# Order of TensorE's work in the opening of a hybrid decoder layer: both growing units' products ahead of the next modulation

## What was changed

- The seven loads of small vectors (`rows`) are issued by ScalarE's queue at the start of its program, and not by SyncE behind the first pair of `w_ada`. TensorE turns them ahead of the first transposes of `x`, and VectorE copies them out before its first pair sums.
- `first_h` writes the high part straight from the source, and after it scales the source a second time into `h_tmp`. Before, the high part was copied from `h_tmp`. `low_h` now also waits for `h_tmp`.
- `modulated(0)` moves into pair 1, behind its first step; `low_h(0)` moves from behind the second to behind the fourth step of pair 1.
- TensorE's order is now modulation j, (j,0), (j,1) for each j. The ten transposes whose result nothing reads are gone.

```diff
+        def whole_h(eng, k):
+
+            if 2 <= k < 6:
+                eng.wait_ge(h_tmp_done, k - 1)
+            else:
+                evacuated(eng, ("xT", 0, k))
...
@@ SyncE @@
-            rows(vec_rows, B_ADA, b_ada.rearrange("l (k p) -> (l k) p", p=P), 48)
...
-            rows(conv_rows, 66, conv_b.rearrange("l (k p) -> (l k) p", p=P), 22)
             first_shares(0)
@@ GpSimd; the same line in VectorE's low_h @@
                 pool.wait_ge(h_hi_done, k + 1)
+                whole_h(pool, k)
@@ ScalarE @@
+            def rows(dst, r0, src, n):
+                act.dma_start(dst[r0:r0 + n, :], src).then_inc(vec_in, 16)
+
+            rows(vec_rows, B_ADA, b_ada.rearrange("l (k p) -> (l k) p", p=P), 48)
...
+            rows(conv_rows, 66, conv_b.rearrange("l (k p) -> (l k) p", p=P), 22)
             b = ready(act, "cT")
...
+                    src = x_turned[:, k - 2, :] if 2 <= k < 6 else ready(act, ("xT", 0, k))[:, :]
                     if 2 <= k < 6:
                         evacuated(act, ("xT", 0, k))
-                        act.activation(h_part(k), x_turned[:, k - 2, :], ACT.Identity, scale=a1[:, k:k + 1],
-                                       bias=mod[:, k:k + 1]).then_inc(h_tmp_done, 1)
-                        act.wait_ge(h_tmp_done, k - 1)
+
+                    def scaled(dst):
+                        return act.activation(dst, src, ACT.Identity, scale=a1[:, k:k + 1], bias=mod[:, k:k + 1])
+
+                    scaled(h_hi[:, k, :]).then_inc(h_hi_done, 1)
+                    if 2 <= k < 6:
+                        scaled(h_part(k)).then_inc(h_tmp_done, 1)
                     else:
-                        b = ready(act, ("xT", 0, k))
-                        release(act.activation(h_part(k), b[:, :], ACT.Identity, scale=a1[:, k:k + 1],
-                                               bias=mod[:, k:k + 1]), ("xT", 0, k))
-                        evacuated(act, ("xT", 0, k))
-                    act.activation(h_hi[:, k, :], h_part(k), ACT.Copy).then_inc(h_hi_done, 1)
+                        release(scaled(h_part(k)), ("xT", 0, k))
@@ TensorE @@
-            for k in range(2):
-                transposed_x(k)
             vector_rows()
-            for k in (2, 3):
+            for k in range(4):
                 transposed_x(k)
             for j in range(KT // 2):
                 first_modulation(j)
-                if j:
-                    growing_products(j - 1, 1)
                 if j == 0:
                     for k in (4, 5):
                         transposed_x(k)
-                    b = claim(pe, ("g", 0, 0))
-                    for i in range(10):
-                        transpose(b[:, 0:P], xn_in[:, 0, 0:P])
                 growing_products(j, 0)
                 if j == 0:
                     for k in (6, 7):
                         transposed_x(k)
-            growing_products(KT // 2 - 1, 1)
+                growing_products(j, 1)
@@ VectorE, in pair_sums @@
-                    if j == 1 and k == 1:
+                    if j and k == (0 if j == 1 else 1):
+                        modulated(j - 1)
+                    if j == 1 and k == 3:
                         low_h(0)
-                    if j > 1 and k == 1:
-                        modulated(j - 1)
@@ VectorE, ahead of the pair sums: the copies of vec stood behind pair 0 @@
+            b = ready(dve, "vec")
+            link(dve.tensor_copy(vec[:, :], b[:, 0:N_VEC]))
...
             dve.wait_ge(rstd_done, 1)
...
             for j in range(KT // 2):
                 pair_sums(j)
-                if j == 0:
-                    b = ready(dve, "vec")
...
-                    modulated(0)
             modulated(KT // 2 - 1)
```

More of the change, by code:

```diff
@@ L556, in _ @@
         def _(sp):
-            def rows(dst, r0, src, n):
-                sp.dma_start(dst[r0:r0 + n, :], src).then_inc(vec_in, 16)
             def load_unit(u, src, slot):
@@ L888, in unit_high @@
                 high_part(u % 2, 16 * (u // 2 + 1))
+            def rows(dst, r0, src, n):
+                act.dma_start(dst[r0:r0 + n, :], src).then_inc(vec_in, 16)
+            rows(vec_rows, B_ADA, b_ada.rearrange("l (k p) -> (l k) p", p=P), 48)
+            rows(vec_rows, G_MIX, g_norm_mix.rearrange("l (k p) -> (l k) p", p=P), 8)
+            rows(vec_rows, G_FFN, g_norm_ffn.rearrange("l (k p) -> (l k) p", p=P), 8)
+            rows(vec_rows, G_HG, g_hg_norm.rearrange("l h p -> (l h) p"), 4)
+            rows(vec_rows, LB, lb_logits.rearrange("l (k p) -> (l k) p", p=P), 8)
+            rows(conv_rows, 0, conv_w.rearrange("l j (k p) -> (l j k) p", p=P), 66)
+            rows(conv_rows, 66, conv_b.rearrange("l (k p) -> (l k) p", p=P), 22)
             b = ready(act, "cT")
@@ L1792, in low_h @@
                 dve.wait_ge(h_hi_done, k + 1)
+                whole_h(dve, k)
                 tt(h_lo[:, k, :], h_part(k), h_hi[:, k, :].bitcast(F32), ALU.subtract).then_inc(h_lo_done[k], 1)
@@ L1799, in low_h2 @@
                    ALU.subtract).then_inc(h2_lo_done[half][0], 1)
+            b = ready(dve, "vec")
+            link(dve.tensor_copy(vec[:, :], b[:, 0:N_VEC]))
+            release(dve.tensor_copy(convc[:, :], b[:, N_VEC:N_VEC + 88]), "vec")
+            link(stt(weighted_bias[:, :], vec[:, B_ADA + KT:B_ADA + 2 * KT], 1.0, vec[:, G_MIX:G_MIX + KT], ALU.add,
+                     ALU.mult))
+            tt(lbd[:, :], vec[:, LB:LB + 4], vec[:, LB + 4:LB + 8], ALU.subtract).then_inc(lbd_done, 1)
             dve.wait_ge(rstd_done, 1)
```

## What the kernel has to compute

```python
mod = jax.nn.silu(c) @ w_ada[l] + b_ada[l]
sh1, sc1, gt1, sh2, sc2, gt2 = [m[:, None, :] for m in jnp.split(mod, N_MOD, axis=-1)]

h = rms_norm(x, g_norm_mix[l]) * (1.0 + sc1) + sh1
proj = h @ w_in[l]                  # 512x1024 by 1024x(IN_COLS)
...                                 # mixers, out projection
h2 = rms_norm(x, g_norm_ffn[l]) * (1.0 + sc2) + sh2
...                                 # channel sub-layer
return rms_norm(x, g_final)
```

## The kernel as it stood

| what | value |
| --- | --- |
| median of 3 runs | 921.41 us (921.31 to 921.88) |
| the profiled execution: time, span | 921.4 us, 919.7 us |
| PE busy | 892.9 us, 97% |
| DVE busy | 584.1 us, 64% |
| ACT busy | 393.5 us, 43% |
| POOL busy | 443.3 us, 48% |
| moved by DMA | 129.94 MB, mean 141 GB/s |

### Its profile

One profiled execution on the slowest core, in us unless ns is written; L12 is line 12 of the kernel. 1 busy time (PEld: TensorE's weight loads), 2 busy tenths in 40 slices (PEclk: granted clock), 3 DMA queues, 4 the chain that ended last, 5 costly groups with the idle time before them and its releaser, 6 DMA issues.

```text
span 919.7 us, 11800 instructions
## 1 busy us (share of the span) xinstructions
PE 892.9 (97%) x4388; PEld 753.8 (82%) x4388; DVE 584.1 (64%) x833; ACT 393.5 (43%) x518; POOL 443.3 (48%) x374
## 2 busy tenths in 40 slices
PE   3999999999999999999999999999999999999996
PEld 2788898988988888888888888888888888888884
DVE  4746668684568979976634526554444445576997
ACT  5534435252425233353322336544444444443534
POOL 2689535353424423445544445865555665541005
PEclk9999999999999999999999999999999999999998
DMA  9942221212253858344535233244344333445552
GB/s 313 285 138 92 92 92 46 92 46 92 74 185 109 260 163 276 125 138 127 183 128 199 73 119 110 92 138 137 137 137 137 119 115 131 137 148 188 202 175 100
DMA packets 99208, 129.94 MB, mean 141 GB/s; under 512 B 2718, under 2 KB 84826, under 8 KB 99166
## 3 DMA queue, kind: packets, MB, share of 16 engines
q1 hardware_dynamic: 99166, 129.37, 42.8%
HBM read 127.23 MB, written 2.13 MB: 141 GB/s over the span
## 4 chain that ended last, share of the span: by engine, by line
PE 42%; issue 30%; POOL 21%; DVE 4%; DMA 1%; ACT 1%; POOLq 0%; SPq 0%; DVEq 0%; ACTq 0%
PE bank L1264 42%; POOL w_lo L779 19%; DVE bank L1774 1%; DVE sl_lo L2306 1%; DMA x_in<-in_x_dram 1%; POOL xg L846 1%; DMA sl_raw<-in_w_down_dram 0%; DVE sl_raw L2299 0%; POOL masks L716 0%; POOL masks L753 0%; DVE xn_ffn L2176 0%; ACT w_hi L875 0%; DVE mix_lo L2314 0%; DVE h_tmp2a L1830 0%; POOL rstd L856 0%
## 5 line engine op out<-in xcount | busy, mean ns | idle before, releaser
L779 POOL TENSOR_TENSOR w_lo<-w_raw,w_hi 128x512 fp32r<-128x512 f32 x248 | 359.8, 1481 | 348.6 <-ACT w_hi L875 344.1
L1264 PE MATMUL bank<-h_hi,w_hi 128*128 128x512 f32 (+1 forms) x880 | 340.3, 390 | 0.7 <-ACT h_hi L910 0.6
L1264 PE MATMUL bank<-h_lo,w_hi 128*128 128x512 f32 (+1 forms) x880 | 337.2, 386 | 0.1
L1264 PE MATMUL bank<-h_hi,w_lo 128*128 128x512 f32 (+1 forms) x880 | 261.4, 386 | 0.0
L1264 PEld LDWEIGHTS bank<-h_hi,w_hi 128*128 128x128 f32 x880 | 165.5, 189 | 34.0 <-issue 0.9
L1264 PEld LDWEIGHTS bank<-h_hi,w_lo 128*128 128x128 f32 x880 | 165.7, 188 | 33.4
L1264 PEld LDWEIGHTS bank<-h_lo,w_hi 128*128 128x128 f32 x880 | 165.4, 188 | 33.2 <-POOL h_lo L760 0.7
L875 ACT ACTIVATE w_hi<-w_raw 128x2048 fp32r<-128x2048 f32 x61 | 116.7, 1913 | 170.9 <-PE bank L1264 167.3
L1264 PE MATMUL bank<-sl_hi,mix_hi 128*128 128x512 f32 x110 | 42.9, 390 | 0.1
L1264 PE MATMUL bank<-sl_hi,mix_lo 128*128 128x512 f32 x110 | 42.8, 389 | 0.0
L1264 PE MATMUL bank<-sl_lo,mix_hi 128*128 128x512 f32 x110 | 42.8, 389 | 0.0
(11 more groups left out here) (288 smaller groups left out, 1385.9 us busy)
## 6 DMA issues: line engine op xcount, KB each, us to landing
w_raw<-in_w_in_dram SPq DMA_DIRECT2D x32, 1024.0 KB, 5.2
w_raw<-in_w_up_dram SPq DMA_DIRECT2D x22, 1024.0 KB, 5.1
ada<-in_w_ada_dram SPq DMA_DIRECT2D x16, 1024.0 KB, 5.3
dn_raw<-in_w_down_dram SPq DMA_DIRECT2D x11, 1024.0 KB, 4.9
sl_raw<-in_w_down_dram SPq DMA_DIRECT2D x22, 512.0 KB, 3.9
ada<-in_w_ada_dram SPq DMA_DIRECT2D x16, 512.0 KB, 8.6
w_raw<-in_w_out_dram SPq DMA_DIRECT2D x4, 1024.0 KB, 5.0
sl_raw<-in_w_down_dram SPq DMA_DIRECT2D x11, 256.0 KB, 4.3
```

The source lines that it names most:

```text
L779: ins = pool.tensor_tensor(wlo[slot][:, cols], raw[slot][:, cols], whi[slot][:, cols].bitcast(F32), ALU.subtract)
L1264: return pe.matmul(o, lhsT, rhs, start=start, stop=stop, **kw)
```

## On the chip

Change in run time: +1.1%.

The changed kernel takes 930.99 us (median of 4 runs, 930.74 to 931.68), the kernel before beside it 921.36 us (921.09 to 921.88). The ratio is 1.011 with a 95% interval of 1.0098 to 1.0122: it is slower by 9.6 us. The forecast was 926.5 us, with a range up to 930.5 us.

A forecast was written before the change was run, and what follows sets the result against it. TensorE, never resting once the growing products start, was taken to bound the kernel: their end 4.8 us later, near 57.0 us, plus 0.3 us for the clock, gave 926.5 us, range 923.3 to 930.5.

The forecast's parts named there:

- Where the change acts: Opening on TensorE: the end moves by whatever moves the growing products' end, from near 52.2 to near 57.0 us, 4.8 us later.
- The lost cover: After each modulation, nothing covers the VectorE step and 0.78 us scaling to the first high part: about 1.4 us PE to PE.
- The 1.2 us more for the low part: Low part after a second scaling and 1.29 us on GpSimd; four matmuls cover 0.9 us, about 1.2 us more idle.
- The clock: Gaps in the opening may bring back the 0.71 clock, which before cost about 1.7 us once; 0.3 us added.
- Modulation 1: Transposes and block (0,1) now stand before modulation 1: at about 30.8 us, where it ran at 28.64 us.
- the ten turns: Ten filler turns taken out of TensorE's opening; they stood in idle time, and no time was counted for them.
- The length of a pair: Three pairs each take 1.0 us modulation, 2.5 idle and 5.6 products, a little less in the last: 26.3 us.
- The other parts of the change: Early vector rows and directly written high part give about 0.6 us a pair, already counted in the terms.
- The way to a gain: VectorE's sums set the pace, TensorE catches up by modulation 3, products end at 51.5 us: 920.7 us; chance of faster 0.06.

## Looking back

### Why the prediction was wrong: the side was right, the half clock was sized at 0.3 us

**Main cause.** TensorE's new order makes the kernel 9.6 us slower, 930.99 us where it was 921.36. The order alone, put into the kernel before, gave 931.02 us; the order of before, put back into the changed kernel, gave 920.55 us. With both units' products ahead of the next modulation, none are left to cover the way from that modulation over VectorE and ScalarE to the first high part. TensorE idles about 1.5 us in each of three pairs, 4.6 us in all, and in this kernel the half clock, 1.2 GHz, follows each time.

**Where the change acts: right.** The forecast said that the end moves by what the end of the growing products moves, the products of the first two units of `w_in` in the opening. They ended 9.0 us later (the first reader of the second unit at 61.23 us for 52.22 us), the span grew by 9.3 us. The forecast had 4.8 us for this step.

**The lost cover: right in kind.** About 1.4 us from modulation to first high part was forecast; the trace shows waits of 1.57, 1.57 and 1.47 us. The 1.2 us more for the low part did not show, only 0.3 us in all: the high parts' matmuls ran at half clock and hid it. With the idle time filled by matmuls the clock stayed up and the wait came out, at 0.87 us in two pairs and 0.21 us in the last.

**The clock: the step that failed.** The term that failed is the half clock: "I add 0.3 us for more of it" took it as one event that might grow a little. It fell in every pair of the changed kernel instead: the granted clock was 0.50 from about 34.2 to 37.5 us in pair 1, and again in pairs 2 and 3, where the kernel before had one such stretch in all. From its first product to the next modulation a pair took 7.3, 7.5 and 7.3 us, where the forecast had 5.6 us of products; of these 5.3 us, 0.3 us are a wait for a low part, so the half clock cost about 5 us. Part of it is no loss, as it hid low waits that the forecast had counted, 1.2 us a pair and less in the last. A run with the ten filler turns back and the idle times filled with matmuls by zero measured what is left: the granted clock stayed at 1.00, and the kernel took 927.35 us, 3.2 to 3.6 us less, net of the low waits that came out. With the turns alone put back it took 930.89 us, so the filled idle times did it. That is most of the 4.5 us by which the forecast fell short. The price of one stretch stood in the trace of before, 1.7 us, and so did an idle time of 1.20 us ahead of it; the new order makes three idle times that are longer. The Trainium skill says, on the page "TensorE: Matmul & The Clock Gate", Part 1, that the slow state is the default and activity releases it, and gives 426.7 ns from start to start for 512 columns there; this trace agrees, with two matmuls in 0.85 us (56.36 to 57.21 us) at a granted clock of 0.50.

**Modulation 1: forecast too early.** 30.8 us was forecast, 31.69 us measured. The forecast put the ten turns at nothing, since they stood in idle time. Without them the first block started slow, at 23.03 us, with about a microsecond for two matmuls, and was done by about 28 us. With the turns back modulation 1 came at 30.73 us, as forecast; with the old order and no turns it came at 29.61 us, a microsecond later than in the kernel before. But in neither case did the final time change. With the old order the half clock ahead of modulation 1 came in place of that behind it, and modulation 3 was no later than before. In the new order, with the turns back, a longer stretch at half clock in pair 2 (11.8 us for 10.0) outweighed a pair 3 without one (8.5 us for 9.7).

**The length of a pair: 26.3 us for three was too little.** The terms were 1.0, 2.5 and 5.6 us, together 9.1 a pair, less in the last. The measured steps are 9.84, 10.02 and 9.7 us, 29.5 us in all. The forecast made the last pair shorter for its shorter low wait; the half clock hid the low waits in all three, so it was hardly shorter. These 3.2 us and the 0.9 us of modulation 1 make up the 4.2 us, but for rounding, by which the products ended later than forecast.

**The other parts of the change: right to count little.** Early loads of the small vectors, direct scaling and no turns gave together, in the old order, 920.55 us for 920.88 us, inside the uncertainty. The direct scaling of the high part shortens the idle time from 2.24 to 1.57 us in the new order; in the old order no wait of TensorE stands there in pairs 1 to 3.

**The way to a gain: closed.** The forecast's way to a gain was that VectorE's sums set the pace, with TensorE catching up by modulation 3. VectorE waited for TensorE's modulation 3 by 4.91 us instead (3.13 and 3.22 us for 1 and 2). TensorE set the pace of VectorE.

**What stays open.** In the kernel with the turns put back the half clock lasted longer in one pair and did not come in another, behind the same idle time; why was not tried. Nor was it tried how much of the 6.5 us left with the idle time filled is the late modulation 1 (31.44 us there) alone.

### What to carry to other kernels

When an engine produces what it needs next by way of two others, keep a block of its own independent work behind the request and ahead of the answer; here where that block stood was worth 9.6 us, and when its inputs were loaded and how they were made nothing that could be measured. Count each new idle time of TensorE twice, once as idle and once as the half clock that may follow, at the price that a stretch has in the trace, and count it for every round of the loop. It does not follow every time, so the forecast's range has to hold both. A wait that a slower clock hides comes back when the clock is mended, so the two can't be added up.

### What the runs showed of the hardware

- Idle times of 1.57, 1.57 and 1.47 us, each behind eight matmuls of a single column, were followed by the 1.2 GHz level in each of three pairs of the changed kernel. With the filler turns back much the same idle times were followed by it twice (once it lasted from about 44.1 to 50.8 us) and once, at 1.47 us, not at all. With six matmuls by an all-zero matrix in their place the granted clock stayed at 1.00 in all three pairs, so matmuls that change nothing held the clock here.
- The granted clock in the rows does not tell all. In the changed kernel it reads 1.00 in the windows from 20 to 30 us, while these matmuls, two to a row, start 0.99 and 1.03 us apart; at 2.4 GHz it is 0.46 us, and no wait for an operand stands at the second row. The kernel with the old order put back has the same work ahead of it and nearly the same spacing there (22.77, 23.76, 24.78 us), and its rows say 0.73 and 0.59:

```profile
23.03 1.19 PE L1273 MATMUL bank<-h_hi,w_hi 128*128 128x512 f32 x2
24.02 1.05 PE L1273 MATMUL bank<-h_hi,w_lo 128*128 128x512 f32 x2
25.05 1.22 PE L1273 MATMUL bank<-h_lo,w_hi 128*128 128x512 f32 x2
```
